# A gated streaming encoder layer on eight cores: the last output panel in two parts of 176 and 88 tokens

## The chip, the cores and the metric

The kernel runs on the 8 cores of one Trainium2 chip. Each core computes its own share of the tokens, and no core waits for another. The metric is the device time of the slowest core in microseconds: the median of three runs before the change is 353.38 us (353.09 to 353.56).

## The reference, cut to what matters

One layer of a trunk with four branches. The change concerns only its last three lines: the output projection, the RMS norm of y over the 1024 channels, and the residual sum.

```python
def rmsnorm(x, g):
    r = lax.rsqrt(jnp.mean(xf * xf, axis=-1, keepdims=True) + EPS)
    return (xf * r).astype(x.dtype) * g

    merged = gates[:, :, 0] * (out_a @ w_branch[l, 0])
    ...
    y = merged @ w_out[l]
    x = x + rmsnorm(y, g_post[l])
```

## The kernel before

Channels lie on the 128 partitions, in 8 groups (`KT` = 8) for the 1024 channels; tokens lie along the free axis. A core has `W` = 264 tokens of its own (8 of the sample, 256 of the prompt). The work is a list of 106 units (`UNITS`), most of them one panel: 128 output channels for all tokens of the core. All engines walk the same list; an engine's program is written out in its own function, and counters (semaphores) between them set the order. A weight panel of 128 x 1024 values is loaded by SyncE into one of 7 slots; ScalarE makes its rounded high part, VectorE the low part, and TensorE multiplies high by high, high by low and low by high (`panel`, line 1069: 8 values of k, 3 matmuls each, 24 in all, in a four-byte type of one pass). Results go to one of 8 PSUM banks, handed out in turn by `take` and `take_side` when the program is built.

The last eight units are ("O", 0, 0) to ("O", 0, 7), the columns of w_out. For each of them, ScalarE squares the panel out of its bank (`y_sq`, line 610), VectorE adds the square to `x_sum` (line 953) and scales the panel by g_post into `yg` (line 955). The sum over the partitions is a product with ones, for three tiles of 88 tokens (`token_squares`, lines 1017 to 1023); it is of a full f32 type and takes two passes a matmul, so six passes in all. The sum of the first seven panels ("Y0") is put in ahead of the last k of the last panel; that of the last panel's square ("Y") follows the panel. VectorE adds the two (line 988), GpSimd takes the power of -1/2 (line 419, one column for each tile), VectorE spreads it onto a diagonal (line 659), and TensorE multiplies ones by the diagonal so that every partition has the root of every token (`spread`, "YB", line 1042).

With it the tail of the program makes x + yg * root in five parts of one or two channel groups (`Y_PARTS`). For the first three, VectorE multiplies (line 998) and GpSimd adds (line 479); for the last two VectorE does both, with a drain between them (lines 1001 and 1003). SyncE stores the parts in the order 0, 1, 3, 2, 4 (line 407). Each store has one run of 264 tokens, 1056 bytes, for each partition and channel group. The program ends when all five have landed.

Of the kernel before, what the change touches and what calls it, by code (L numbers as in the profile page):

```python
# [111 lines left out]
for _u, (_n, _ph, _i) in enumerate(UNITS):  # L112
    _conv = CONV_STEPS[0] <= _u <= CONV_STEPS[-1]
    if _u == CONV_STEPS[0]:
        CONV_USES = [_taken[b] for b in CONV_BANKS]
        for _b in CONV_BANKS:
            _taken[_b] += 1
    if _u in PRODUCT_AT:
        take_side(f"P{PRODUCT_AT[_u]}")
    if _n == "AZ":  # L120
        take_side(f"X{_i}")
    for _job, _at in (("MEAN", CENTRE_AT), ("VAR", VAR_AT), ("VB", SCALE_AT)):
        if _u == _at:
# [16 lines left out]
    if _u == NU - 1:  # L140
        take_side("Y0")
    UNIT_DONE.append(_done)
take_side("Y")
take_side("YB")


SIG = {x: n for n, x in enumerate(x for x in UNITS if x[0] in ("BB", "CZ", "AZ", "DZ", "BZ") or (x[0] == "G" and x[1] < 3))}
# [51 lines left out]
def build(nc, x_t, xc_t, w_all, cols, bs_rows, lnv_rows, ws_t, pool_w, y_t, states_out, v_s):  # L199
# [130 lines left out]
    def free(key):  # L330
        return acc_free[BANK[key]]
# [21 lines left out]
              (lnv, lnv_rows.partition_broadcast(P))]  # L353


    POW = {n: i + 1 for i, n in enumerate(["R", "V", "VAR", "Y"])}
    POW_DIAG = {n: i + 1 for i, n in enumerate(["R", "VAR", "Y"])}

    block = nc.Block()
    blk = block.__enter__()  # L360
# [2 lines left out]
    def _(sp):  # L363
# [50 lines left out]
    def _(pool):  # L414
# [28 lines left out]
        for u, (name, ph, i) in enumerate(UNITS):  # L443
# [27 lines left out]
                split_low(item)  # L471
            for item in SPLITS.get(u, ()) if u == AT["BR", 3, KT // 2 - 1] else ():
                split_low(item)
        power("Y", W)

        for n in range(Y_POOL):
            pool.wait_ge(y_scaled, n + 1)
            m = slice(*Y_PARTS[n])
            pool.tensor_tensor(x[:, m, OWN:NB], x[:, m, OWN:NB], yg[:, m, :], ALU.add).then_inc(y_ready[n], 1)

    @blk.scalar
    def _(act):
# [77 lines left out]
        for u, (name, ph, i) in enumerate(UNITS):  # L560
# [30 lines left out]
            elif name in ("CZ", "AZ", "DZ", "BZ"):  # L591
                act.wait_ge(acc_done, DONE[key])
                sigmoid(key, bank(key), W).then_inc(sig_ready, 1)
            elif (name, ph) == ("G", 3):
                act.wait_ge(acc_done, DONE[key])
                if i == 0:
                    act.wait_ge(states_ready, 1)
                    act.wait_ge(v_stored, 16)
                act.activation(gate3[:, i, :], bank(key), ACT.Sigmoid,
                               bias=c1("b_gate", BRANCHES[ph] * KT + i)).then_inc(gate3_ready, 1)  # L600
                act.drain().then_inc(free(key), 1)
            elif name == "G":
                act.wait_ge(acc_done, DONE[key])
                sigmoid(key, bank(key), W, c1("b_gate", BRANCHES[ph] * KT + i)).then_inc(sig_ready, 1)
                act.drain().then_inc(free(key), 1)
            elif name == "O":
                act.wait_ge(acc_done, DONE[key])
                if i >= 2:
                    act.wait_ge(y_sq_used, i - 1)
                act.activation(y_sq[:, i % 2, :], bank(key), ACT.Square).then_inc(y_squared, 1)  # L610
            tap_products(u)
            if u == SQUARE_AT - 1:

# [10 lines left out]
                split_high(item)  # L624
            for item in SPLITS.get(u, ()) if u == AT["BR", 3, KT // 2 - 1] else ():
                split_high(item)

    @blk.vector
    def _(dve):
# [20 lines left out]
        def square_mean(job, n):  # L650

            add_eps(job, n)
            dve.drain().then_inc(pow_in, 1)  # L653

        def diagonals(job, n):

# [170 lines left out]
        for u, (name, ph, i) in enumerate(UNITS):  # L827
# [115 lines left out]
            elif name == "O":  # L943
# [11 lines left out]
                dve.tensor_scalar(yg[:, i, :], bank(key), c1("g_post", i), None, ALU.mult).then_inc(free(key), 1)  # L955

            conv_taps(u)
            if u == SUM_AT:
# [24 lines left out]
                dve.tensor_tensor(ln_y, ln_y, ln_sig[:, :, :], ALU.mult)  # L983
                dve.drain()

        nt, m = token_tiles(W)
        dve.wait_ge(side_done, SIDE["Y"] + 1)
        dve.tensor_tensor(r_in[0:m, 0:nt], bank("Y")[0:m, 0:nt], r_in[0:m, 0:nt], ALU.add).then_inc(pow_in, 1)
        diagonals("Y", W)
        dve.wait_ge(side_done, SIDE["YB"] + 1)  # L990
        spare = [b for b in range(BANKS) if b != BANK["YB"]]
        two = next(b for b in spare if b + 1 in spare)
        one = next(b for b in spare if b not in (two, two + 1))
        for n, part_ in enumerate(Y_PARTS):
            m, k = slice(*part_), part_[1] - part_[0]
            spread_bank = bank("YB").unsqueeze(1).to_broadcast([P, k, W])
            if n < Y_POOL:
                dve.tensor_tensor(yg[:, m, :], yg[:, m, :], spread_bank, ALU.mult).then_inc(y_scaled, 1)
            else:
                scaled_y = acc[:, two:two + 2, 0:W] if k == 2 else acc[:, one:one + 1, 0:W]  # L1000
                dve.tensor_tensor(scaled_y, yg[:, m, :], spread_bank, ALU.mult)
                dve.drain()
                dve.tensor_tensor(x[:, m, OWN:NB], x[:, m, OWN:NB], scaled_y, ALU.add).then_inc(y_ready[n], 1)

    @blk.tensor
    def _(pe):
# [10 lines left out]
        def token_squares(job, summed, count, mean, n, src=x_sum):  # L1017

            bank_free(job)
            pe.wait_ge(summed, count)  # L1020
            nt, m = token_tiles(n)
            for t in range(nt):
                ins = pe.matmul(bank(job)[0:m, t:t + 1], src[:, t * m:(t + 1) * m], mean[:, 0:1], start=True, stop=True)  # L1023
            ins.then_inc(side_done, 1)

        def all_squares():

# [111 lines left out]
        for u, (name, ph, i) in enumerate(UNITS):  # L1139
# [25 lines left out]
            elif name == "O":  # L1165
                def before(k):
                    if i == 0:
                        pe.wait_ge(res_lo_done, SPLIT["merged", k] + 1)
                    if i == KT - 1 and k == KT - 1:

                        token_squares("Y0", y_sq_used, KT - 1, ones_dm, W)

                if i == 0:
                    panel((name, ph, 0), s, 0, KT, mg_hi, mg_lo, 0, W, before, range(0, LATE))
                    pe.wait_ge(w_lo_done, u - HALVED + 2)
                    for ks in (range(0, LATE), range(LATE, KT)):
                        if ks.start:
                            panel((name, ph, 0), s, 0, KT, mg_hi, mg_lo, 0, W, before, ks)
                        panel((name, ph, 1), (u + 1) % SLOTS, 0, KT, mg_hi, mg_lo, 0, W, None, ks)
                elif i > 1:  # L1180
# [117 lines left out]
```

## Time and profile before

| | |
|---|---|
| median of three runs | 353.38 us (353.09 to 353.56) |
| the profiled execution, as recorded | 353.31 us |
| span of its slowest core (core 5), first to last instruction | 351.5 us |
| spans of the eight cores | 349.6 to 351.5 us |
| busy: TensorE, VectorE, ScalarE, GpSimd | 95%, 79%, 60%, 15% |
| read from HBM, written | 57.83 MB, 1.40 MB |

The profile comes from one execution, and its times count from the first instruction of the core. PE is TensorE's matmuls and PEld its weight loads, DVE is VectorE, ACT ScalarE, POOL GpSimd, SP SyncE; a q behind a name is the engine's sequencer. A line such as L1079 is a line of the kernel, which can be that of a helper. Durations of matmuls are from issue to their modelled end and overlap, so what one costs is read from the distance of starts.

### The profile page before, as it was taken

How to read it: one execution, taken by the hardware profiler on the slowest of the kernel's cores; microseconds unless marked ns; L12 is line 12 of the kernel's file. 1: busy time of each engine (PE TensorE's matmuls, PEld its weight loads, DVE VectorE, ACT ScalarE, POOL GpSimd, SP SyncE). 2: the span in 40 equal slices, each digit the busy share in tenths (PEclk: the TensorE clock that was granted, in tenths of full speed). 3: DMA queues.
4: the chain of work that ended last, by engine and by line, in shares of the span. 5: the costliest groups of instructions: out<-in, count | busy, mean ns of one | idle time of the engine just before them, and what ended most of it. 6: DMA issues, size and time to landing. Idle time of an engine off the chain costs nothing.

```text
span 351.5 us, 6752 instructions; the slowest of 8 cores (349.6 to 351.5 us)
## 1 busy us (share of the span) xinstructions
PE 334.9 (95%) x2586; PEld 328.8 (94%) x2586; DVE 276.5 (79%) x415; ACT 209.7 (60%) x359; POOL 51.7 (15%) x57
## 2 busy tenths in 40 slices
PE   6999899999999999999999999999989999999970
PEld 6899788999999999999999999999989999999960
DVE  2858988898976987779988988999987557886424
ACT  3954275454543878858657888888864647555100
POOL 0011341223331100000002000000000002363003
PEclk9899999999999999999999999999999999999995
DMA  6999334554443565555555565555554545553003
GB/s 163 328 315 274 134 119 125 176 179 156 147 157 144 179 195 181 181 180 180 178 182 182 183 201 182 179 178 179 181 184 146 183 156 181 176 185 116 0 0 124
DMA packets 18208, 59.66 MB, mean 170 GB/s; under 512 B 1984, under 2 KB 3392, under 8 KB 18176
## 3 DMA queue, kind: packets, MB, share of 16 engines
q1 hardware_dynamic: 18176, 59.24, 52.3%
q8 instruction: 20, 0.33, 0.4%
q14 instruction: 12, 0.10, 0.1%
HBM read 57.83 MB, written 1.40 MB: 168 GB/s over the span
## 4 chain that ended last, share of the span: by engine, by line
PE 89%; DVE 5%; DMA 2%; DVEq 1%; issue 1%; SPq 0%; ACT 0%; POOL 0%
PE acc L1079 81%; PE acc L1097 3%; DMA xa<-in_x_t 2%; DVE w_lo L634 1%; DVE xs L813 1%; PE acc L1133 1%; PE acc L1060 1%; PE acc L1042 1%; PE acc L1115 1%; PE acc L1111 1%; PE acc L1049 0%; DVE h_lo L819 0%; PE acc L1023 0%; PE acc L1033 0%; PE acc L1058 0%
## 5 line engine op out<-in xcount | busy, mean ns | idle before, releaser
L1079 PE MATMUL acc<-h_hi,w_hi 128*128 128x264 f32 (+2 forms) x544 | 156.0, 287 | 0.9 <-DVEq L732 0.9
L1079 PE MATMUL acc<-h_hi,w_lo 128*128 128x264 f32 (+2 forms) x544 | 155.2, 285 | 0.0
L1079 PE MATMUL acc<-h_lo,w_hi 128*128 128x264 f32 (+2 forms) x544 | 155.2, 285 | 0.0
L634 DVE TENSOR_TENSOR w_lo<-w_raw,w_hi 128x1024 fp32r<-128x1024 f32 x102 | 128.1, 1263 | 12.1 <-ACT w_hi L489 3.3
L489 ACT ACTIVATE w_hi<-w_raw 128x1024 fp32r<-128x1024 f32 x102 | 107.2, 1055 | 36.2 <-DMA w_raw<-in_w_all 32.7
L1079 PEld LDWEIGHTS acc<-h_hi,w_hi 128*128 128x128 f32 x544 | 102.3, 188 | 1.2 <-issue 1.1
L1079 PEld LDWEIGHTS acc<-h_lo,w_hi 128*128 128x128 f32 x544 | 102.4, 188 | 0.1
L1079 PEld LDWEIGHTS acc<-h_hi,w_lo 128*128 128x128 f32 x544 | 102.3, 188 | 0.0
L523 ACT ACTIVATE tap<-glu,col 128x256 f32<-128x256 f32 x120 | 51.0, 497 | 1.3
L728 DVE TENSOR_TENSOR acc<-acc,tap 128x1024 f32<-128x1024 f32 x29 | 35.6, 1226 | 3.7 <-ACT tap L523 2.6
L1079 PE MATMUL acc<-out_hi,w_lo 128*128 128x264 f32 x128 | 36.3, 284 | 0.0
L1079 PE MATMUL acc<-out_hi,w_hi 128*128 128x264 f32 x128 | 36.2, 283 | 0.0
L1079 PE MATMUL acc<-out_lo,w_hi 128*128 128x264 f32 x128 | 36.2, 283 | 0.0
L433 POOL TENSOR_TENSOR out_lo<-res,out_hi 128x264 fp32r<-128x264 f32 x16 | 17.2, 1076 | 112.5 <-ACT out_hi L511 112.5
L1079 PE MATMUL acc<-xg_hi,w_hi 128*128 128x324 f32 x64 | 21.5, 336 | 3.8 <-DVEq L669 1.7
L1079 PEld LDWEIGHTS acc<-out_hi,w_hi 128*128 128x128 f32 x128 | 24.1, 188 | 0.0
L1079 PEld LDWEIGHTS acc<-out_lo,w_hi 128*128 128x128 f32 x128 | 24.0, 188 | 0.0
L1079 PEld LDWEIGHTS acc<-out_hi,w_lo 128*128 128x128 f32 x128 | 24.0, 188 | 0.0
L419 POOL TENSOR_TENSOR r_col<-r_in,nhalf 88x3 f32<-88x3 f32 (+1 forms) x3 | 2.7, 905 | 125.0 <-DVEq L653 103.8
L1079 PE MATMUL acc<-xg_lo,w_hi 128*128 128x324 f32 x64 | 20.2, 316 | 0.0
L1079 PE MATMUL acc<-xg_hi,w_lo 128*128 128x324 f32 x64 | 20.2, 316 | 0.0
L1079 PE MATMUL acc<-mg_hi,w_hi 128*128 128x264 f32 x64 | 18.3, 286 | 0.0
(152 smaller groups left out, 404.9 us busy)
## 6 DMA issues: line engine op xcount, KB each, us to landing
w_raw<-in_w_all SPq DMA_DIRECT2D x102, 512.0 KB, 3.4
w_raw<-in_w_all SPq DMA_DIRECT2D x4, 256.0 KB, 7.6
xa<-in_x_t SPq DMA_DIRECT2D x3, 325.0 KB, 7.4
out_y_t<-xa SPq DMA_DIRECT2D x3, 264.0 KB, 2.5
lnv<-in_lnv_rows SPq DMA_DIRECT2D x1, 512.0 KB, 8.8
col<-in_cols SPq DMA_DIRECT2D x1, 370.0 KB, 10.4
xa<-in_x_t SPq DMA_DIRECT2D x2, 162.5 KB, 4.5
bsx<-in_bs_rows SPq DMA_DIRECT2D x1, 272.0 KB, 7.1
```

Of the source, the lines that this page charges most:

```text
L433: pool.tensor_tensor(lo[:, c, :], src, f(hi)[:, c, :], ALU.subtract).then_inc(res_lo_done, 1)
L489: act.activation(w_hi[s][:, :], w_raw[s][:, :], ACT.Copy).then_inc(w_hi_done, 1)
L523: ins = act.activation(tap[:, t % 2, c, :], glu[:, c, at:at + PT], ACT.Copy, scale=c1("conv_w", c * CK + t))
L634: dve.tensor_tensor(w_lo[s][:, :], w_raw[s][:, :], f(w_hi[s]), ALU.subtract).then_inc(w_lo_done, 1)
L728: dve.tensor_tensor(dst, conv_ps, tap[:, t % 2, :, :], ALU.add).then_inc(tap_used, 1)
L813: dve.scalar_tensor_tensor(xs[:, k, own], x[:, k, :], xa[:, k, 0:1], r_bc[:, own], ALU.mult, ALU.mult).then_inc(xs_ready, 1)
L1042: pe.matmul(bank(job, n), ones[0:m, :], diag[0:m, 0:n], start=True, stop=True).then_inc(side_done, 1)
L1060: ins = pe.matmul(out[:, ST + t * P:ST + (t + 1) * P], v_n[:, t, head], ws[:, c, :], start=True, stop=True)
L1079: ins = pe.matmul(bank(key, n), wt[s][:, wk], part[:, k, c0:c0 + n], start=(k == 0 and m == 0), stop=(k == nk - 1 and m == 2))
L1097: ins = pe.matmul(bank(key, WB), part[:, 2 * r + kk, cols_], wt[s][:, wk], start=(r == 0 and kk == 0 and m == 0), stop=(last and kk == 1 a ...
L1111: pe.matmul(bank(key, WB)[0:DEC, :], h_chunk[:, k, 0:DEC], w_lo[s][:, wk], start=False, stop=False)
L1115: ins = pe.matmul(bank(key, WB), h_chunk[:, k, :], w_hi[s][:, wk], start=(k == 0), stop=(k == KT - 1))
```

## The change

The last panel becomes two: the first 176 tokens (head, in the old bank) and the last 88 (tail, in a bank of its own, "O_TAIL"), each with its own 24 matmuls over the same weights. The products for the norm are split likewise. "Y0" now stands ahead of k = 1 of the tail, and the head's own sum of squares ("Y_HEAD", two tiles) ahead of k = 5; the tail's ("Y_TAIL", one tile) follows the panel, and then the two products with diagonals, "S_HEAD" and "S_TAIL". GpSimd takes two powers, VectorE makes two diagonals. The final sum is made in six parts, each of 352 columns: four channel pairs of the head, two channel quadruples of the tail. GpSimd adds three of them. Four stores are issued by SyncE in the order 0, 3, 1, 4, and two, those of the tail, by ScalarE in the order 2, 5.

```diff
+TILE = 88
+HEAD_T, TAIL_T = slice(0, 2 * TILE), slice(2 * TILE, 3 * TILE)
-Y_PARTS = [(0, 2), (2, 4), (4, 5), (5, 7), (7, 8)]
+Y_PARTS = [(HEAD_T, 0, 2), (HEAD_T, 2, 4), (TAIL_T, 0, 4), (HEAD_T, 4, 6), (HEAD_T, 6, 8), (TAIL_T, 4, 8)]
 Y_POOL = 3
-Y_STORES = (0, 1, 3, 2, 4)
+Y_STORES_SP, Y_STORES_ACT = (0, 3, 1, 4), (2, 5)
...
# SyncE (ScalarE the same at its end, with Y_STORES_ACT)
-        for n in Y_STORES:
-            m = slice(*Y_PARTS[n])
+        for n in Y_STORES_SP:
+            t, a, b = Y_PARTS[n]
             sp.wait_ge(y_ready[n], 1)
-            sp.dma_start(y_t[:, m, :], x[:, m, OWN:NB]).then_inc(stored, 16)
+            sp.dma_start(y_t[:, a:b, t], x[:, a:b, OWN:NB][:, :, t]).then_inc(stored, 16)
...
# GpSimd
-        power("Y", W)
+        inverse_root("Y_HEAD", r_col[0:TILE, 0:2], r_in[0:TILE, 0:2])
+        inverse_root("Y_TAIL", r_col[0:TILE, 2:3], r_in[0:TILE, 2:3])
...
# ScalarE
-                act.activation(y_sq[:, i % 2, :], bank(key), ACT.Square).then_inc(y_squared, 1)
+                if i < KT - 1:
+                    act.activation(y_sq[:, i % 2, :], bank(key), ACT.Square).then_inc(y_squared, 1)
+                else:
+                    act.activation(y_sq[:, i % 2, HEAD_T], bank(key, 2 * TILE), ACT.Square).then_inc(y_squared, 1)
+                    act.wait_ge(acc_done, DONE["O_TAIL"])
+                    act.activation(y_sq[:, i % 2, TAIL_T], bank("O_TAIL", TILE), ACT.Square).then_inc(y_squared, 1)
...
# VectorE
+        dve.wait_ge(side_done, SIDE["Y_HEAD"] + 1)
+        dve.tensor_tensor(r_in[0:TILE, 0:2], bank("Y_HEAD")[0:TILE, 0:2], r_in[0:TILE, 0:2], ALU.add).then_inc(pow_in, 1)
+        y_diagonals("Y_HEAD", 0, 2)
+        dve.wait_ge(side_done, SIDE["Y_TAIL"] + 1)
+        dve.tensor_tensor(r_in[0:TILE, 2:3], bank("Y_TAIL")[0:TILE, 0:1], r_in[0:TILE, 2:3], ALU.add).then_inc(pow_in, 1)
+        dve.tensor_scalar(yg[:, KT - 1, TAIL_T], bank("O_TAIL", TILE), c1("g_post", KT - 1), None, ALU.mult)
+        y_diagonals("Y_TAIL", 2, 1)
...
+        def scaled_part(n):
+            t, a, b = Y_PARTS[n]
+            job, width = ("S_HEAD", 2 * TILE) if t is HEAD_T else ("S_TAIL", TILE)
+            root = bank(job, width).unsqueeze(1).to_broadcast([P, b - a, width])
+            dve.wait_ge(side_done, SIDE[job] + 1)
             if n < Y_POOL:
-                dve.tensor_tensor(yg[:, m, :], yg[:, m, :], spread_bank, ALU.mult).then_inc(y_scaled, 1)
+                dve.tensor_tensor(yg[:, a:b, t], yg[:, a:b, t], root, ALU.mult).then_inc(y_scaled, 1)
             else:
...
+                dve.tensor_tensor(scaled_y, yg[:, a:b, t], root, ALU.mult)
+                dve.drain()
+                dve.tensor_tensor(xo, xo, scaled_y, ALU.add).then_inc(y_ready[n], 1)
+
+        scaled_part(0)
+        scaled_part(1)
+        scaled_part(3)
+        scaled_part(2)
+        scaled_part(4)
+        scaled_part(5)
...
# TensorE
+                def in_tail(k):
+                    if k == 1:
                         token_squares("Y0", y_sq_used, KT - 1, ones_dm, W)
+                    if k == 5:
+                        token_squares("Y_HEAD", y_squared, KT, ones_dm, 2 * TILE, y_sq[:, (KT - 1) % 2, :])
...
+                elif i == KT - 1:
+                    panel((name, ph, i), s, 0, KT, mg_hi, mg_lo, 0, 2 * TILE)
+                    panel("O_TAIL", s, 0, KT, mg_hi, mg_lo, 2 * TILE, TILE, in_tail)
...
-        token_squares("Y", y_squared, KT, ones_dm, W, y_sq[:, (KT - 1) % 2, :])
-        spread("YB", "Y", W)
+        token_squares("Y_TAIL", y_squared, KT + 1, ones_dm, TILE, y_sq[:, (KT - 1) % 2, :], 2)
+        y_spread("S_HEAD", "Y_HEAD", HEAD_T)
+        y_spread("S_TAIL", "Y_TAIL", TAIL_T)
```

## Rows read from the trace of the kernel before

**Rows 1.** The page's first line, and the last chain's shares by engine.

```profile
span 351.5 us, 6752 instructions; the slowest of 8 cores (349.6 to 351.5 us)
...
PE 89%; DVE 5%; DMA 2%; DVEq 1%; issue 1%; SPq 0%; ACT 0%; POOL 0%
```

**Rows 2.** The last chain in order of time: start us, us, who, tile, line.

```profile
267.06 0.45 PE acc L1015 x2
...
286.01 52.22 PE acc L1079 x429
338.23 0.40 PE acc L1023 x6
338.62 0.48 PE acc L1079 x3
...
339.12 0.40 ACT y_sq L610
...
339.66 0.61 PE acc L1023 x6
...
340.53 0.85 POOL r_col L419
...
341.41 0.44 DVE diag L659
...
341.99 1.24 PE acc L1042 x2
...
343.25 0.70 DVE yg L998
...
346.66 0.45 issue
347.11 0.43 DVE xa L1003
```

**Rows 3.** Timeline of TensorE, matmuls of 512 columns: start us, us, engine, line.

```profile
45.45 0.39 PE L1097 MATMUL acc<-w_hi,h_hi 128*128 128x512 f32 x1
...
46.85 0.40 PE L1097 MATMUL acc<-w_hi,h_hi 128*128 128x512 f32 x1
```

**Rows 4.** Weight loads: two of the timeline, then the panels' group (us, mean ns).

```profile
89.45 0.52 PEld L1060 LDWEIGHTS acc<-ws,v_n 128*128 128x128 f32 x4
...
339.63 0.54 PEld L1023 LDWEIGHTS acc<-ones_dm,y_sq 128*88 128x88 f32 x6 [0.75 <-issue]
...
L1079 PEld LDWEIGHTS acc<-mg_hi,w_hi 128*128 128x128 f32 x50 | 9.4, 188 | 0.0
```

**Rows 5.** Busy us of PE, PEld, DVE, ACT, POOL by stretch; then PEclk, DMA.

```profile
340.50:341.00 0.50, 0.00 (x0) 0.00 (x0) 0.00 (x0) 0.00 (x0) 0.47 (x1) 1.00 0.00 0
341.00:341.50 0.50, 0.00 (x0) 0.00 (x0) 0.09 (x1) 0.00 (x0) 0.38 (x1) 0.56 0.00 0
```

**Rows 6.** VectorE's products and GpSimd's sums: ns min/median/max; VectorE's timeline last.

```profile
L998 DVE TENSOR_TENSOR yg<-yg,acc x3: 420/696/705, 343.2 to 344.5; 128x528 f32<-128x528 f32 x2, 128x264 f32<-128x264 f32 x1
...
L479 POOL TENSOR_TENSOR xa<-xa,yg x3: 743/1210/1212, 344.0 to 346.4; 128x528 f32<-128x528 f32 x2, 128x264 f32<-128x264 f32 x1
...
343.25 1.66 DVE L998 TENSOR_TENSOR yg<-yg,acc 128x528 f32<-128x528 f32 x3 [1.40 <-PE acc L1042]
```

**Rows 7.** The line of the stores: ns min/median/max, first and last start; landing.

```profile
L407 SPq DMA_DIRECT2D out_y_t<-xa x5: 389/467/540, 345.3 to 347.9; - x5
...
DMA to landing us min/median/max: 2.4/2.7/3.2
```

**Rows 8.** DMA view of 345.0 to 351.5, 40 slices; queue: packets, MB, share.

```profile
GB/s 0 0 0 0 0 0 6 208 364 357 370 280 78 0 175 351 312 338 371 325 375 292 344 312 312 325 377 351 312 78 26 20 19 19 7 0 0 0 0 0
...
q1 hardware_dynamic: 1104, 1.08, 48.7%
q14 instruction: 1, 0.01, 0.3%
```

**Rows 9.** The same of 225 to 245, weight panels.

```profile
q1 hardware_dynamic: 960, 3.49, 55.1%
```

More of the change, by code:

```diff
@@ L140 @@
     if _u == NU - 1:
+        _done += 1
+        take("O_TAIL")
+        DONE["O_TAIL"] = _done
         take_side("Y0")
+        take_side("Y_HEAD")
     UNIT_DONE.append(_done)
-take_side("Y")
-take_side("YB")
+for _job in ("Y_TAIL", "S_HEAD", "S_TAIL"):
+    take_side(_job)
 SIG = {x: n for n, x in enumerate(x for x in UNITS if x[0] in ("BB", "CZ", "AZ", "DZ", "BZ") or (x[0] == "G" and x[1] < 3))}
@@ L353, in build @@
               (lnv, lnv_rows.partition_broadcast(P))]
-    POW = {n: i + 1 for i, n in enumerate(["R", "V", "VAR", "Y"])}
-    POW_DIAG = {n: i + 1 for i, n in enumerate(["R", "VAR", "Y"])}
+    POW = {n: i + 1 for i, n in enumerate(["R", "V", "VAR", "Y_HEAD", "Y_TAIL"])}
+    POW_DIAG = {n: i + 1 for i, n in enumerate(["R", "VAR", "Y_HEAD", "Y_TAIL"])}
     block = nc.Block()
@@ L626, in _ @@
                 split_high(item)
+        for n in Y_STORES_ACT:
+            t, a, b = Y_PARTS[n]
+            act.wait_ge(y_ready[n], 1)
+            act.dma_start(y_t[:, a:b, t], x[:, a:b, OWN:NB][:, :, t]).then_inc(stored, 16)
     @blk.vector
@@ L653, in square_mean, with y_diagonals @@
             dve.drain().then_inc(pow_in, 1)
+        def y_diagonals(job, t0, nt):
+            dve.wait_ge(pow_done, POW[job])
+            m = TILE
+            dve.tensor_tensor(diag[0:m, t0 * m:(t0 + nt) * m].rearrange("p (t q) -> p t q", q=m),
+                              ident[0:m, 0:m].unsqueeze(1).to_broadcast([m, nt, m]),
+                              r_col[0:m, t0:t0 + nt].unsqueeze(2).to_broadcast([m, nt, m]), ALU.mult).then_inc(diag_ready, 1)
         def diagonals(job, n):
@@ L954, in _ @@
                 dve.drain().then_inc(y_sq_used, 1)
-                dve.tensor_scalar(yg[:, i, :], bank(key), c1("g_post", i), None, ALU.mult).then_inc(free(key), 1)
+                own = slice(0, W) if i < KT - 1 else HEAD_T
+                dve.tensor_scalar(yg[:, i, own], bank(key, own.stop), c1("g_post", i), None, ALU.mult).then_inc(free(key), 1)
             conv_taps(u)
@@ L984, in _ @@
                 dve.drain()
[L986 to L996, printed above, removed]
+        dve.wait_ge(side_done, SIDE["Y_HEAD"] + 1)
@@ new lines, in _ @@
+        dve.tensor_tensor(r_in[0:TILE, 0:2], bank("Y_HEAD")[0:TILE, 0:2], r_in[0:TILE, 0:2], ALU.add).then_inc(pow_in, 1)
[4 more added lines that the diff above has]
+        y_diagonals("Y_TAIL", 2, 1)
+        busy = {BANK[key] for key in ("S_HEAD", "S_TAIL", "O_TAIL", ("O", 0, KT - 1))}
@@ L997, in _ @@
+        spare = [b for b in range(BANKS) if b not in busy]
+        def scaled_part(n):
+            t, a, b = Y_PARTS[n]
+            job, width = ("S_HEAD", 2 * TILE) if t is HEAD_T else ("S_TAIL", TILE)
+            root = bank(job, width).unsqueeze(1).to_broadcast([P, b - a, width])
+            dve.wait_ge(side_done, SIDE[job] + 1)
             if n < Y_POOL:
-                dve.tensor_tensor(yg[:, m, :], yg[:, m, :], spread_bank, ALU.mult).then_inc(y_scaled, 1)
+                dve.tensor_tensor(yg[:, a:b, t], yg[:, a:b, t], root, ALU.mult).then_inc(y_scaled, 1)
@@ L999, in _ @@
             else:
-                scaled_y = acc[:, two:two + 2, 0:W] if k == 2 else acc[:, one:one + 1, 0:W]
-                dve.tensor_tensor(scaled_y, yg[:, m, :], spread_bank, ALU.mult)
+                scaled_y = acc[:, spare[n - Y_POOL], 0:(b - a) * width].rearrange("p (m t) -> p m t", t=width)
+                xo = x[:, a:b, OWN:NB][:, :, t]
+                dve.tensor_tensor(scaled_y, yg[:, a:b, t], root, ALU.mult)
                 dve.drain()
-                dve.tensor_tensor(x[:, m, OWN:NB], x[:, m, OWN:NB], scaled_y, ALU.add).then_inc(y_ready[n], 1)
+                dve.tensor_tensor(xo, xo, scaled_y, ALU.add).then_inc(y_ready[n], 1)
@@ L1015, in channel_mean, with token_squares @@
             pe.matmul(bank(job, n), mean[:, :], x_sum[:, 0:n], start=True, stop=True).then_inc(side_done, 1)
-        def token_squares(job, summed, count, mean, n, src=x_sum):
+        def token_squares(job, summed, count, mean, n, src=x_sum, t0=0):
             bank_free(job)
@@ L1022, in token_squares, with y_spread @@
             for t in range(nt):
-                ins = pe.matmul(bank(job)[0:m, t:t + 1], src[:, t * m:(t + 1) * m], mean[:, 0:1], start=True, stop=True)
+                ins = pe.matmul(bank(job)[0:m, t:t + 1], src[:, (t0 + t) * m:(t0 + t + 1) * m], mean[:, 0:1],
+                                start=True, stop=True)
             ins.then_inc(side_done, 1)
+        def y_spread(job, of, t):
+            bank_free(job)
+            pe.wait_ge(diag_ready, POW_DIAG[of])
+            n = t.stop - t.start
+            pe.matmul(bank(job, n), ones[0:TILE, :], diag[0:TILE, t], start=True, stop=True).then_inc(side_done, 1)
         def all_squares():
```

8 lines of the change are left out of this document (4 added, 4 removed).

## The prediction

> **What bounds the kernel now.** I read the page's first line and its chain by engine first [rows 1]: TensorE has 89% of the path. Then I read the chain in order of time [rows 2]. TensorE runs the panels without a stop to 339.10 us; from there the chain changes engine at every step, over ScalarE, TensorE, GpSimd, VectorE and TensorE again to the first product of y with its root at 343.25, then VectorE alone to 347.54, then the stores to the end at 351.5. So the last 12.4 us are a serial tail, and the change lies wholly in it and in the last panel. Third I read what a matmul costs: 429 panel matmuls of 264 columns take 52.22 us, 0.122 us each [rows 2]; six steps of 512 columns take 1.40 us, 0.233 us each [rows 3]. By these two, 0.45 ns a column is the pace of the columns. Weights have a pace of their own [rows 4]: four loads of 128 columns take 0.52 us with 0.19 us for one, so they follow each other every 0.11 us, though their matmuls have 128 columns; six loads of 88 columns follow each other every 0.076 us although their matmuls have one column. At 264 columns the load is just hidden.
>
> **The change part by part.** Times are those of this execution: span 351.5, recorded time 353.31, so 1.8 us lie around the span, and it is 0.07 under the median 353.38.
>
> The panel. Before, 24 matmuls x 0.122 = 2.92 us, with the six passes of the sum of squares (0.40) among them. After, 24 matmuls of 176 columns and 24 of 88. The columns alone would ask 0.082 and 0.043 us, but each has its own weight load: I take 0.11 for both [rows 4], 48 x 0.11 = 5.28. The six passes stay, now early in the tail panel. The head's own four passes are new before k = 5: 4 x 0.076 = 0.30. Together +2.66 us: the panel's end goes from 339.10 to 341.76. Bounds of the pace: 0.107 at the low end of the loads, and 0.122, the row of 264 columns, on the high side of the likely; +0.6 us at that end. The panel starts at 338.23 - 21 x 0.122 = 335.67 [rows 2]. Its waits are free: the head ends near 338.4, its square is done on ScalarE near 338.8 and is asked for near 340.4; the sum over the first seven panels is asked for at 338.6, later than now.
>
> A rule of columns alone stands against this. By the Trainium skill (TensorE: Matmul & The Clock Gate, "Back-to-back issue gap") an isolated matmul takes N / 2.4 + 2.5 ns, which would be 76 and 39 ns, some 2.8 us for the 48. By that the panel costs nothing more; what rows of the columns give for the same case is the fourth rival below.
>
> The tail's norm. Before, 339.10 to 343.25 = 4.15 us [rows 2]. After, for the 88 tokens only: the square shrinks from 0.39 (a third of the columns; between 0 and 0.26 less, I take 0.15); two passes instead of six, -0.31; r_in, GpSimd's power with its hops (0.85 for three columns; for two or one I take the same) stay, and VectorE's scaling of the tail's y lies beside that 0.85 (its operations of 264 columns take 0.42 to 0.44, so one of 88 can't fill it); the diagonal shrinks from 0.44, by 176 columns x 1.06 ns (VectorE's slope, 0.70 against 0.42 us for 528 and 264 columns [rows 6]) = -0.19. TensorE's product with the diagonal and both hops, 341.85 to 343.25 = 1.40, leave the path: VectorE goes from the tail's diagonal straight to head parts. The cover: the head's squares are in near 340.7, its root near 341.8, its diagonal near 342.15. TensorE takes the tail's two passes first (from about 342.2), then the head's product, at half clock some 0.9 us: ready near 343.4, before the 343.86 at which it is wanted. The cover is 0.4 us thick; if it is gone, up to that much comes back. The tail's product is wanted 1.9 us later and is ready near 344.8. Together -2.05. But the queue of VectorE has the tail's diagonal ahead of all head parts, so these wait for the tail's power on GpSimd: the head's early root brings the first part forward by nothing. It starts at 343.25 + 2.66 - 2.05 = 343.86.
>
> The parts. Before: three products for GpSimd and two pairs on VectorE, 4.29 us. In it is one stop of 0.45 us "issue" before the last instruction [rows 2], where the first such pair has 0.09. After: six parts of 352 columns, three of them pairs, nine instructions. One takes 0.42 + 88 x 1.06 ns = 0.51; the next starts 0.62 - 0.19 = 0.43 after the last [rows 6], within a pair 0.60 (it drains first). In order: five steps of 0.43, three of 0.60, and 0.51 = 4.46. The stop: none to three times; I keep one, +0.36. 4.82 - 4.29 = +0.53. The last part is ready at 348.68 instead of 347.54. GpSimd's three additions of 352 columns (0.74 + 88 x 1.78 ns = 0.90 each) are done at 347.24.
>
> The stores. Before, the last is issued at 347.9 though its part was ready at 347.54, as SyncE is busy 0.5 us with each [rows 7]. After, it goes on ScalarE's queue, which holds only store 2 before it and nothing behind: -0.35. No row shows a DMA of ScalarE; I price it as one of SyncE's. From issue to first bytes 0.85 us (345.27 to 346.1) and from last bytes to landing 0.5 us (350.6 to 351.1) [rows 7, 8]. In between, before: 2.4 us of traffic at 300 to 370 GB/s, then 0.7 us at 20 GB/s, which is one engine of 16 (1056 bytes in 46 ns, from 48.7% of 6.5 us x 16 over 1104 packets), beside one packet of instructions in the window [rows 8]. After: head stores 16 packets per engine of 704 bytes, tail stores 32 of 352 bytes. No row has such packets. Time goes with bytes: 3.49 MB in 960 packets take 184 ns each [rows 9], 1.08 MB in 1104 take 46 [rows 8], both 0.05 ns a byte. This gives 31 and, at the least, 16 ns; the other end is 46 ns, as for the packet of 1056 bytes. I take 20, near the rule of bytes. Stores 2 and 4 start to move near 348.15 and take 32 x 20 + 16 x 31 = 1.14 us, to 349.3. Store 5 is issued at 348.7, moves from 349.55 for 0.64 us, then the lagging engine's 0.7 and 0.5 for the landing: 351.4, 2.7 after its issue against 3.2: -0.5. At 46 ns it waits for the others until 350.35 and moves 1.47: +1.6 us.
>
> The Trainium skill (DMA: Bandwidth & Descriptors, "Specifications") asks at least 512 B for line rate, with read-modify-write below it. Every tail store is below it, so by this rule its packets cost more than their bytes ask; that is the second rival.
>
> **Sum.** +2.66 - 2.05 + 0.53 - 0.35 - 0.5 = +0.3: 353.31 + 0.3 = 353.6 us. The gain of the split is paid for by the second set of weight loads.
>
> **The rivals.** First, faster: the 0.7 us of the single late engine goes, and the 0.36 stop with it. For it: both hang on what the engines fetch or issue at that instant (one instruction packet in the window, an idle time with no releaser), and the instruction streams change. Against: all eight cores end alike. 353.6 - 0.7 - 0.36 = 352.5; it decides if the last store lands under 2.2 us after issue. 12%.
> Second, slower: small packets cost by their number, 46 ns. Place: the two tail stores. It decides above about 27 ns, from where it and the 0.3 of the sum are over 0.7 us. For it: small writes that fill no whole row of y_t; against: the proportion in [rows 8, 9]. 353.6 + 1.6 = 355.2. 20%.
> Third, slower: matmuls under 264 columns of this type fall to the pace of the plain f32 one, 0.45 us for 264 columns [rows 2], 1.7 ns a column: 0.30 and 0.15 us instead of 0.11, 24 x (0.19 + 0.04) = +5.5: 359. No row has this type under 264 columns. Against: only f32 shows two records for each matmul. 7%.
> Fourth, faster: the loads of this type hide at 176 and 88 columns, and the pace is that of the columns: 24 x (0.082 + 0.043) = 3.0 instead of 5.28: 351.3. Against: its loads last 188 ns, like those that set the pace [rows 4]. 6%.
> Fifth, slower: the granted clock falls inside the tail panel. Now it falls near 341.0, 1.9 us after the last panel matmul [rows 5], and was at 1 as long as panels ran. At half clock a load could take up to twice 0.11: up to +2.6, about 355 if it falls midway. 7%.
>
> **How the numbers follow.** The rest, 48%, is the forecast, 353.6, with its own range 352.9 to 354.3 (pace 0.107 to 0.122, stop none to twice, cover 0.4). About 0.2%, 0.7 us, is what a measurement of this kernel can tell from no change: 352.7 to 354.1. Of the forecast's 48%, 38 lie within, 9 above and 1 below; of the first rival's 12%, 5 lie within; of the second's 20%, 2. Faster 0.14, same 0.45, slower 0.41. The range takes in the first and second rivals and part of the fifth and leaves the third and fourth out: 352.4 to 355.4.
>
> **What would show each step.** The panel: starts of the 176- and 88-column matmuls 0.11 us apart and an end near 341.8; 0.08 and 0.04 or 0.3 and 0.15 mean a rival. The cover: no wait of VectorE for the head's product. The order: the first head part right behind the tail's diagonal, at about 343.9, though the head's root came 1.5 us before. Parts: 4.5 to 4.9 us. The last store: issued within 0.1 us of its part, landed 2.7 us later; share of the queue over packets gives their cost. What would make it wrong most: the cost of 352-byte packets, then the matmul's pace.

## The result and the profile after

The changed kernel takes 354.18 us (353.94 to 354.74, 10 runs), the kernel before beside it 353.22 us; the ratio is 1.0031, 95% interval 1.0022 to 1.0040. That is +1.1 us by the ratio (+1.0 by the medians), where +0.3 was forecast. The profiled execution of the changed kernel took 354.07 us with a span of 352.3, against 353.31 and 351.5.

The page's first line and the last chain's shares by engine, to be read against [rows 1]:

```profile
span 352.3 us, 6815 instructions; the slowest of 8 cores (349.5 to 352.3 us)
...
PE 89%; DVE 5%; DMA 2%; DVEq 1%; issue 1%; SPq 0%; ACT 0%; POOL 0%
```

The shares are the same. The chain of the changed kernel in order of time (start us, us, who, tile, line), against [rows 2]:

```profile
337.89 0.63 PE acc L1126 x6
338.52 0.43 PE acc L1062 x6
338.95 1.38 PE acc L1126 x12
340.33 0.28 PE acc L1062 x4
340.61 1.31 PE acc L1126 x9
341.92 0.02 issue
341.94 0.25 ACT y_sq L624
342.19 0.14 issue
342.33 0.44 PE acc L1062 x2
342.77 0.02 issue
342.79 0.16 DVE r_in L1018
342.95 0.07 issue
343.02 0.56 POOL r_col L426
343.58 0.02 issue
343.60 0.24 DVE diag L678
...
346.62 0.07 issue
346.70 0.52 DVE xa L1035
347.22 0.44 DVEq L1034
347.66 0.07 issue
347.73 0.52 DVE xa L1035
```

The last panel ends at 341.92 instead of 339.10, the long walk over the engines is short, and no product of TensorE with a diagonal stands in it. VectorE's timeline (start us, us, line, shapes; idle before in brackets) shows the first part right behind the tail's diagonal:

```profile
343.60 0.24 DVE L678 TENSOR_TENSOR diag<-col,r_col 88x88 f32<-88x88 f32 x1 [0.44 <-POOL r_col L426]
343.77 0.94 DVE L1029 TENSOR_TENSOR yg<-yg,acc 128x352 f32<-128x352 f32 x2
```

It starts at 343.77 (343.86 was forecast), and the last part is done at 348.25. The stores' two lines (ns min/median/max, first and last start; landing), against [rows 7]:

```profile
L414 SPq DMA_DIRECT2D out_y_t<-xa x4: 404/484/1304, 345.3 to 347.6; - x4
...
DMA to landing us min/median/max: 2.5/3.0/3.6
...
L645 ACTq DMA_DIRECT2D out_y_t<-xa x2: 379/410/442, 347.2 to 348.3; - x2
...
DMA to landing us min/median/max: 3.2/3.4/3.6
```

The last store is issued at 348.3, at once, but lands 3.6 us later, where 2.7 was forecast. One of SyncE's issues lasted 1.3 us; in the lines of before, none took over 0.54. The DMA view of 345.0 to 352.5 in 40 slices, against [rows 8]:

```profile
GB/s 0 0 0 87 0 0 150 310 274 162 8 19 45 53 270 255 225 331 300 293 269 257 302 312 344 319 274 248 257 253 209 53 19 2 0 0 0 0 0 0
...
q1 hardware_dynamic: 1088, 0.72, 33.2%
q10 hardware_dynamic: 1056, 0.36, 20.7%
q8 instruction: 1, 0.02, 0.8%
q14 instruction: 1, 0.01, 0.7%
```

There is a hole behind the first store's traffic, under SyncE's long issue, and then all others in one stretch at 209 to 344 GB/s. The single engine at 20 GB/s that ended the kernel before is nearly gone.

One core is not the eight. I measured the same phases on every core of every run. "Panel" goes from the start of ScalarE's square of the seventh panel, which stands where TensorE begins the last one, to the start of the last square; "norm" from there to the first part, "landing" from the last issue to the last landing. The last column is the whole way from the first of these instants to the end of the core, which comes 0.4 us behind the last landing. Median of the cores, and the range:

```
                      panel             norm        parts  ready->issue  landing           whole way
before                3.42              4.12 (3.58) 4.29   0.39          3.30 (3.20-3.98)  15.84
after                 6.07 (6.07-6.56)  1.83 (1.69) 4.48   0.03          3.25 (3.03-3.60)  16.12
after, a second run   6.10 (6.07-6.64)  1.83 (1.69) 4.48   0.03          3.35 (3.00-3.69)  16.34
```

(In brackets under norm: cores where the clock was still full for the squares.) By the median core the change costs +0.3 us, the size that was forecast. The time is that of the slowest core, and between the slowest cores of these two executions the whole way grows by 0.85 (15.82 on core 5 before, 16.67 on core 4 after): the changed kernel has a spread in the panel (three cores of eight lose 0.2 to 0.5 us) that the kernel before doesn't have, and core 4, the slowest, is one of the three.

### The profile page after: what moved, and what is told of

It reads as the page before. It is cut to its first block, busy times and chain, and to the rows that moved or that the text cites. A ratio compares the mean times of both kernels' runs of the same rounds, so it can differ in the third digit from the quotient of the medians.

```text
span 352.3 us, 6815 instructions; the slowest of 8 cores (349.5 to 352.3 us)
## 1 busy us (share of the span) xinstructions
PE 338.4 (96%) x2612; PEld 332.2 (94%) x2612; DVE 277.6 (79%) x420; ACT 209.8 (60%) x360; POOL 52.5 (15%) x58
## 3 DMA queue, kind: packets, MB, share of 16 engines
q10 hardware_dynamic: 1056, 0.36, 0.4%
## 4 chain that ended last, share of the span: by engine, by line
PE 89%; DVE 5%; DMA 2%; DVEq 1%; issue 1%; SPq 0%; ACT 0%; POOL 0%
PE acc L1126 82%; PE acc L1144 3%; DMA xa<-in_x_t 2%; DVE w_lo L653 1%; DVE xs L840 1%; PE acc L1180 1%; PE acc L1107 1%; PE acc L1162 1%; PE acc L1158 1%; DVE xa L1035 0%; PE acc L1062 0%; PE acc L1096 0%; DVE h_lo L846 0%; DVEq L1034 0%; PE acc L1080 0%
## 5 line engine op out<-in xcount | busy, mean ns | idle before, releaser
L426 POOL TENSOR_TENSOR r_col<-r_in,nhalf 97x4 f32<-97x4 f32 (+3 forms) x4 | 3.1, 781 | 126.7 <-DVEq L672 103.6
L509 ACT ACTIVATE sig<-acc,col 128x264 f32<-128x264 f32 x24 | 11.3, 471 | 15.6 <-PE acc L1126 15.6
L1126 PE MATMUL acc<-mg_hi,w_lo 128*128 128x264 f32 (+2 forms) x72 | 20.5, 285 | 0.0
L1126 PE MATMUL acc<-mg_lo,w_hi 128*128 128x264 f32 (+2 forms) x72 | 20.5, 284 | 0.0
```

What stands on the lines that cost most here:

```text
L509: return act.activation(sig[:, SIG[key] % SIGS, 0:n], src, ACT.Sigmoid, bias=bias)
L1126: ins = pe.matmul(bank(key, n), wt[s][:, wk], part[:, k, c0:c0 + n], start=(k == 0 and m == 0), stop=(k == nk - 1 and m == 2))
```

## The experiments

Each was run beside the kernel before; ratios are to it, with their 95% intervals. Two of the three groups ran on chips where the kernel before itself took 354.4 us, so ratios and phases decide, not the bare time.

**The panel's split alone** (one bank, same norm, parts and stores):

```diff
-                elif i > 1:
+                elif 1 < i < KT - 1:
                     panel((name, ph, i), s, 0, KT, mg_hi, mg_lo, 0, W, before)
+                elif i == KT - 1:
+                    panel((name, ph, i), s, 0, KT, mg_hi, mg_lo, 0, 176, done=False)
+                    panel((name, ph, i), s, 0, KT, mg_hi, mg_lo, 176, 88, before, at=176)
```

> The kernel before with one edit: the last panel's 24 matmuls of 264 columns become 24 of 176 and 24 of 88 into the same bank. Norm, parts and stores are those of before. My theory, a weight load of 0.11 us sets the pace of each of the 48: the panel grows by 48 x 0.111 - 24 x 0.122 = 2.4 us, nothing hides it, so 353.2 + 2.4 = 355.6 us, with ScalarE's last square 2.4 us later against its sixth. Rival, the pace is that of the columns (0.082 and 0.043 us): no growth, 353.3 us. Rival, the clock: on cores where the granted clock falls in the second half the panel grows by up to 0.5 more, and the slowest core is one of them: 355.9.

Measured: ratio 1.0107 (1.0085 to 1.0130), +3.8 us. The panel takes 5.76 us on six cores, +2.34, which is the forecast's +2.66 less the head's four passes (0.30), as they are not in it; 5.88 and 6.07 on two. The norm's walk takes 4.53 on five cores, as more of it runs at the lower clock. The whole way of the median core is 18.59, +2.75; that is under the interval's low end of +3.0 us, and what the rest of the +3.8 is stays open. A matmul of 88 columns costs the same as one of 176, 0.11 us from start to start, and neither follows its columns: this is the load's pace. The fourth and the third rival fall. TensorE's timeline of the changed kernel says it line by line (start us, us; starts 0.11 apart, then the clock falls and they go to 0.21):

```profile
340.80 0.29 PE L1126 MATMUL acc<-mg_hi,w_hi 128*128 128x88 f32 x1
340.92 0.29 PE L1126 MATMUL acc<-mg_lo,w_hi 128*128 128x88 f32 x1
341.03 0.29 PE L1126 MATMUL acc<-mg_hi,w_lo 128*128 128x88 f32 x1
341.14 0.34 PE L1126 MATMUL acc<-mg_hi,w_hi 128*128 128x88 f32 x1
341.27 0.42 PE L1126 MATMUL acc<-mg_lo,w_hi 128*128 128x88 f32 x1
341.48 0.42 PE L1126 MATMUL acc<-mg_hi,w_lo 128*128 128x88 f32 x1
```

**Two queues in the kernel before** (stores 2 and 4 moved to ScalarE):

```diff
-Y_STORES = (0, 1, 3, 2, 4)
+Y_STORES, Y_STORES_ACT = (0, 1, 3), (2, 4)
```

> The kernel before with one edit: its stores 2 and 4 are issued by ScalarE instead of SyncE. My theory: the last store is issued 0.35 us earlier, right behind its part, and lands that much earlier: 352.9 us. Rival, the transfers of all five stores run back to back and set the landing whatever the issue is: 353.2 us, with issue to landing longer by what the issue is earlier.

Measured: ratio 1.0022 (0.9994 to 1.0050). The last part's wait for its issue fell from 0.39 to 0.03 us, and issue to landing grew from 3.30 to 3.59. The earlier issue bought next to nothing. Two readings fit: the store waits for those ahead of it, or for an engine that carries a packet of instructions, which starts 0.8 to 0.9 us behind the last part in both kernels. This run doesn't tell them apart. My term of -0.35 was right as a step and worth little.

**Parts and stores alone** (whole panel, whole norm, the six parts and two queues of the change):

```diff
-Y_PARTS = [(0, 2), (2, 4), (4, 5), (5, 7), (7, 8)]
+Y_PARTS = [(HEAD_T, 0, 2), (HEAD_T, 2, 4), (TAIL_T, 0, 4), (HEAD_T, 4, 6), (HEAD_T, 6, 8), (TAIL_T, 4, 8)]
...
-Y_STORES = (0, 1, 3, 2, 4)
+Y_STORES_SP, Y_STORES_ACT = (0, 3, 1, 4), (2, 5)
```

> The kernel before with the second half of the change alone: panel and norm whole, the final sum in the six parts of 352 columns (four of the head, two of the tail) and six stores on two queues. My theory: the parts take 4.48 us instead of 4.29, the last store is issued 0.36 us earlier behind its part, and issue to landing stays near 3.25 us: -0.2, 353.0 us. Rival, the stores of 704 and 352 bytes a run are what made the changed kernel slower than my sum: about +0.7, 353.9 us.

Measured: ratio 1.0003 (0.9985 to 1.0022). The time can't be told from that of the kernel before. The parts take 4.85 us and hold the stop that I had kept (forecast 4.82); with the change's norm ahead of them they take 4.48, and the stop is gone. Landing: 2.93 us, between the 2.7 of the forecast and the 3.25 of the changed kernel. SyncE's longest issue is 0.50.

**The head's root early.** The head's squares are asked for at k = 2 of the tail's panel and its product with the diagonal at k = 7; VectorE scales the first head parts before it turns to the tail's sum:

```diff
-                    if k == 5:
+                    if k == 2:
                         token_squares("Y_HEAD", y_squared, KT, ones_dm, 2 * TILE, y_sq[:, (KT - 1) % 2, :])
+                    if k == 7:
+                        y_spread("S_HEAD", "Y_HEAD", HEAD_T)
```

> The changed kernel with the head's root used as soon as it can be: the head's sum of squares goes ahead of k = 2 of the tail panel, its product with the diagonal ahead of k = 7, and VectorE makes parts 0, 1 and 3 while the tail's norm is still under way (GpSimd adds part 0 before the tail's power). My theory, the head's root was ready in the changed kernel but waited behind the tail's diagonal in VectorE's queue: three parts, 1.9 us, leave the path, the product put into the panel gives 0.3 back: 354.2 - 1.6 = 352.6 us. Rival, the stores' traffic sets the end and takes the gain: the last store's issue to landing grows, 353.6 us or more. Rival, the clock: more gaps in TensorE's work let the granted clock fall earlier and the tail panel grow by over 0.5: 353.1 us.

Measured: ratio 0.9986 (0.9960 to 1.0013), not the gain that was expected. The first part now starts 0.3 to 0.5 us before the tail's square. But only two cores keep a panel of 6.4 us; the others take 6.7 to 7.7. The windows of core 3 (busy us and count of PE, PEld, DVE, ACT and POOL, then the granted clock) show it at half clock through the tail's panel:

```profile
339.50:340.00 0.50, 0.50 (x4) 0.50 (x4) 0.00 (x0) 0.00 (x0) 0.00 (x0) 0.50 0.00 0
340.00:340.50 0.50, 0.50 (x4) 0.50 (x4) 0.00 (x0) 0.00 (x0) 0.00 (x0) 0.50 0.00 0
340.50:341.00 0.50, 0.50 (x3) 0.50 (x3) 0.00 (x0) 0.00 (x0) 0.00 (x0) 0.50 0.00 0
```

Four matmuls in 0.5 us, though TensorE had no idle time ahead of it. So the change leaves the head's early root unused behind the tail in VectorE's queue; taking it forward shortens the way by 0.8 us on the two cores with a full clock (15.02 and 15.03 us), and the clock takes that back on the others.

**The changed kernel a second time, in a new group**, for the spread of its phases (no edit).

> The changed kernel itself, beside the kernel before and the three kernels below on one chip. My theory: the tail of the program (from ScalarE's square of panel 6 to the end) takes 16.1 us on a core whose granted clock holds through the panel and up to 0.5 more where it falls in it, against 15.8 before: slower by 0.3 to 1 us, ratio 1.001 to 1.003. Rival: the stores make it slower by more than the panel, and issue to landing is over 3.5 us on all cores.

Measured: ratio 1.0031 (1.0019 to 1.0043), and again three cores with 6.26 to 6.64 in the panel; a fourth has 6.13.

**A wide tail.** The tail's 24 matmuls stream 240 columns, of which only the last 88 are read:

```diff
-                    panel("O_TAIL", s, 0, KT, mg_hi, mg_lo, 2 * TILE, TILE, in_tail)
+                    panel("O_TAIL", s, 0, KT, mg_hi, mg_lo, W - WIDE, WIDE, in_tail)
```

> The changed kernel with one size changed: the tail panel's 24 matmuls take the last 240 tokens instead of the last 88, into the tail's own bank, and only the last 88 results are read. Theory, the weight load sets the pace: 240 columns cost 24 x 0.111 us like 88, within 0.1 us for the panel. Rival, the pace is that of the columns: 24 x (0.111 - 0.043) = 1.6 us more if the narrow ones had run at it. For the clock, two theories: either it falls in the panel because TensorE streams few columns in the tail, then with 240 columns it holds on all eight cores to the panel's end, the panel from ScalarE's sixth square is 6.05 us everywhere instead of 6.04 to 6.5, and the time is 0.2 to 0.5 us under the changed kernel's; or it falls whatever is streamed, then one to three of eight cores still show a longer panel.

Measured: ratio 1.0014 (1.0002 to 1.0025). The panel takes 6.21 us on all eight cores, 0.14 over the 6.07 of a full clock with 88 columns, and the norm 1.69 on all. The windows of its slowest core, same columns:

```profile
340.00:340.50 0.50, 0.50 (x7) 0.50 (x6) 0.16 (x1) 0.00 (x0) 0.06 (x1) 1.00 0.00 0
340.50:341.00 0.50, 0.50 (x6) 0.50 (x6) 0.00 (x0) 0.00 (x0) 0.50 (x1) 1.00 0.00 0
341.00:341.50 0.50, 0.28 (x3) 0.09 (x1) 0.33 (x1) 0.18 (x1) 0.13 (x1) 1.00 0.00 0
```

and of the changed kernel:

```profile
340.50:341.00 0.50, 0.50 (x7) 0.50 (x7) 0.16 (x1) 0.00 (x0) 0.12 (x1) 1.00 0.00 0
341.00:341.50 0.50, 0.50 (x6) 0.50 (x5) 0.00 (x0) 0.00 (x0) 0.50 (x1) 0.73 0.00 0
341.50:342.00 0.50, 0.40 (x2) 0.25 (x2) 0.34 (x1) 0.06 (x1) 0.07 (x1) 0.50 0.00 0
```

The columns that nobody reads remove the fall inside the panel on every core. The instant of the fall shows how: against the start of the last square it comes 1.5 to 4.1 us later on the cores of the kernel before, between 1.4 us earlier and 1.5 us later in the two runs of the change, and 2.0 to 5.0 us later here. Which cores lose time, and how much, goes with that instant: 0.49 us where the fall is 1.2 ahead, 0.21 where it is 0.6 ahead. The time went from 354.41 to 353.84 in the same group, ratio 1.0014 against 1.0031: about 0.6 of the 1.1 us, with intervals that still touch (1.0025 and 1.0019). In the profiled execution four cores landed in 3.55 to 3.82, so that the longest whole way (16.65) is no shorter than the change's (16.66): the gain in time stands on the ratios alone. The mechanism is the fifth rival's, shown by its removal; its size is known no better than that.

**Both: head's root early, wide tail.**

> The kernel with the early root of the head (e6), with the tail panel of 240 columns. In e6 the panel took 6.4 us on three cores and 6.7 to 7.7 on five, where the granted clock fell in it. If the narrow tail makes the clock fall, it is now 6.4 to 6.5 on all cores, the time from the sixth square to the end is 15.0 us against 15.8 before, and the kernel takes 353.2 - 0.8 - 0.2 = 352.3 us, the fastest of all. If the clock falls whatever is streamed, the panel stays at 6.4 to 7.7 and the time at that of e6, within 0.3 us of before.

Measured: ratio 0.9984 (0.9976 to 0.9993), faster than both kernels, though by 0.6 us and not the 0.9 that was expected. Panel 6.53 on all cores, the parts begin 0.33 before the tail's square and last 5.52, landing 2.54 to 2.81, the whole way 15.09.

**Stores of whole rows** in the changed kernel. The sums go to a tile of their own in which a partition's 352 values lie together, and the output is laid out by parts, which the host puts back in order outside the timed kernel:

```diff
-            sp.dma_start(y_t[:, a:b, t], x[:, a:b, OWN:NB][:, :, t]).then_inc(stored, 16)
+            sp.dma_start(y_t[:, n, :], yo[:, n, :]).then_inc(stored, 16)
```

> The changed kernel with each of the six parts written to a tile of its own and stored as one run of 1408 bytes a partition (the output is laid out by parts; 128 runs a store instead of 256 or 512). Theory, the time of the stores goes with bytes and with when SyncE and ScalarE issue them: landing 0 to 0.3 us earlier, 353.9 to 354.2 us. Rival, the number of runs is what makes the last store take 3.0 to 3.6 us from issue to landing where I had 2.7: it falls to about 2.6 us and the time by 0.6 us or more.

Measured: ratio 1.0011 (0.9992 to 1.0030). Issue to landing 2.00 to 2.28 us, where the changed kernel has 3.03 to 3.60; the whole way 15.03 (16.12). The number of the runs, their length and the output's layout change together here. SyncE's long issue is still there (0.66 to 1.14 us on seven cores), and so is the clock's fall (6.48 and 6.58 on two, 6.18 on a third).

**Whole rows in the kernel before** (its five stores, 128 runs each of 2112 or 1056 bytes; `yo` as above):

```diff
-            sp.dma_start(y_t[:, m, :], x[:, m, OWN:NB]).then_inc(stored, 16)
+            sp.dma_start(y_t[:, m, :], yo[:, m, :]).then_inc(stored, 16)
```

> The kernel before, with one thing altered: the five parts of the last sum are written to a tile of their own in which a partition's rows lie together, so that each of the five stores has 128 runs of 2112 or 1056 bytes in place of 256 or 128 runs of 1056; norm, panel and parts as before. Theory (the number of runs sets the time from a store's issue to its landing): 3.2 to 3.4 us become 2.1 to 2.6, the total falls by 0.8 to 1.0, 352.3 to 352.6 us. Rival (the 0.7 us by which one engine was late in the kernel before is the instruction fetch of 8192 bytes, which this edit leaves where it is): issue to landing stays over 3.0 and the time is 353.1 to 353.4 us.

Measured: ratio 0.9989 (0.9962 to 1.0016). Issue to landing 3.10 to 3.33, hardly less than before; the whole way 15.59 against 15.84. The rival held: here something else than the number of runs ends the kernel. The DMA view of 345 to 353:

```profile
GB/s 0 0 0 0 42 359 391 422 138 0 74 380 401 380 370 432 370 312 354 359 354 217 26 21 26 21 0 0 0 0 0 0 0 0 0 0 0 0 0 0
```

The single engine at 21 to 26 GB/s stands there for 0.8 us, as in [rows 8].

**All together: early root, wide tail, whole rows.**

> Three edits on the changed kernel: the head's root and its product run while TensorE is in the tail's panel, the tail's panel has 240 columns of which 88 are used, and each of the six stores has 128 runs of 1408 bytes. Without the last edit this ran at 352.79 us, with 2.54 to 2.81 us from the last issue to the landing. Theory (number of runs): 2.0 to 2.3, so 352.2 to 352.4 us, and faster than both kernels by 0.25% and more. Rival (the other edits had already spread the stores, and nothing of the landing is left to take): 352.7 to 352.8 us.

Measured: ratio 0.9957 (0.9929 to 0.9985), 0.5 to 2.5 us faster than the kernel before. The whole way takes 14.48 us, 1.36 less than before and 0.6 less than without whole rows: the shortest of all. Landing is 1.97 to 2.01 on seven cores and 2.84 on the eighth. DMA views, first core 7 (346 to 353), one of the seven:

```profile
GB/s 105 354 394 177 272 338 306 97 56 314 338 274 65 8 24 209 378 362 97 0 0 0 0 145 370 370 322 346 338 161 8 0 0 0 0 0 0 0 0 0
```

then core 1 (344 to 350.5), the eighth:

```profile
GB/s 373 174 284 329 312 156 17 234 329 413 165 9 17 26 225 381 347 96 0 0 9 9 26 286 364 364 321 355 338 174 35 26 17 26 9 0 0 0 0 0
...
q8 instruction: 1, 0.02, 1.8%
q14 instruction: 1, 0.01, 0.8%
```

The late engine is back on core 1 alone. I measured it by the last landing against the third last: 0.82 us there, at most 0.06 on the seven others. And core 1 alone has an instruction packet of 16384 bytes (q8) among its stores, at 345.52 for 1.85 us, 1.8 us before the last issue; the others had theirs 7.9 us and more before it, or after the landing. The same stands in the early root's run: core 3 alone has that packet 1.9 us before the last issue, and it alone is late, by 0.88 us (the others at most 0.09). In the kernel before, and with its whole rows, the packet of 8192 bytes (q14) moves 0.43 to 0.53 us behind the last issue on all eight cores, and all eight are late, by 0.55 to 0.79; where it lasted longest in the kernel before (1.28 and 1.62 us, cores 0 and 1), the landing took longest (3.67 and 3.98).

**Wide tail and whole rows in the changed kernel.**

> The changed kernel with the tail's panel at 240 columns (353.84 us by itself) and six stores of 128 runs of 1408 bytes (353.28 us by itself, where three cores lost up to 0.5 us to the clock in the tail's panel). Theory (the two causes add): panel 6.18 on every core, issue to landing 2.0 to 2.3 instead of 3.05 to 3.82, so 352.6 to 352.9 us. Rival (the slowest core is slow by something else, as SyncE's long issue): 353.2 to 353.4 us.

Measured: ratio 0.9970 (0.9948 to 0.9993). Panel 6.21 and norm 1.69 on all cores, landing 1.99 to 2.72, the whole way 15.17: 0.67 less than before. The two causes add, and with both taken away the change is faster than the kernel before. Against the kernel before with whole rows too (0.9989) the gain of this run (0.9970) and of the last one (0.9957) is not clear of the intervals.

**All six stores on SyncE** in the changed kernel:

```diff
-Y_STORES_SP, Y_STORES_ACT = (0, 3, 1, 4), (2, 5)
+Y_STORES_SP, Y_STORES_ACT = (0, 3, 1, 2, 4, 5), ()
```

> The changed kernel with all six stores on SyncE. By my prediction's term the last issue then waits 0.35 us for the issue before it, and the time is 354.5 to 354.6 us. By what the kernel before with two queues showed (an earlier issue only waits for the transfers ahead of it) the landing stands where it was, 354.0 to 354.3 us. Rival (one queue keeps its stores in order and SyncE's long issue is paid in line): 354.9 us and more.

Measured: ratio 1.0005 (0.9980 to 1.0031): the time can't place it. By phases the last part waits 0.03 to 1.13 us for its issue and then lands in 3.00 to 3.40; the whole way 16.49 against 16.12 and 16.34. One core (6) pays a SyncE issue of 1.90 us in line. By the whole way the second queue is worth 0.15 to 0.4 us; the time doesn't show it.

## Why the prediction was right, and where it missed

The sign was right, and the time lies in the range; the size was low: +0.3 against +1.1. A change too small to be told from none had the larger chance (0.45, against 0.41 for slower), and slower is what came. Step by step, core 4 of the changed kernel against [rows 2, 7]:

- **Panel, +2.66.** Right in its mechanism and size: 6.07 against 3.42 on five cores is +2.65. The pace of 0.11 for both widths is what the timeline shows. The Trainium skill (TensorE: Matmul & The Clock Gate, "Back-to-back issue gap") has 39 ns by its formula for an isolated matmul of 88 columns, and says that in a stream the load and the matmul set the spacing together. The formula is not this case, as this trace has 111 ns at 88 and at 176 columns; that the load has its part in the spacing agrees with the trace.
- **The clock, left to the fifth rival at 7%.** This is the first step that failed: "the granted clock falls inside the tail panel" came true, on three cores of eight, late and not midway, and it cost them 0.2 to 0.5 us and not up to 2.6. Because the slowest core sets the time, it costs about 0.6 us of it (wide tail; the intervals touch). I had treated it as a whole case with a big price, not as a small price on a part of the cores.
- **Norm, -2.05.** Measured 1.85 (341.92 to 343.77) against 4.15, -2.30. The mis-sized term is GpSimd's power: 0.55 us for one column and 0.69 for two, not 0.85 for any number. The cover held on its thin edge: the head's product was ready at 343.56 (342.62 and 0.94), the first part began at 343.77. That the head's early root brings nothing was right, and the early root shows what lay unused.
- **Parts, +0.53.** Measured +0.19: the arithmetic without a stop (4.46) was right (4.48), the stop kept was not there. With the old norm ahead of it, it is.
- **Issue, -0.35.** Measured -0.36, 0.39 to 0.03, but it gave next to nothing, as the kernel before with two queues shows.
- **Issue to landing, -0.5.** The second step that failed: 3.60 on core 4 and 3.25 at the median, against 2.7. Packets are one reason. From the DMA view, 20.7% of 7.5 us x 16 over 1056 is 23.5 ns for a packet of 352 bytes (20 taken), and 33.2% over 1088 is 36.6, some 39 without the 64 small ones, for 704 bytes (31 taken): 2.1 instead of 1.8 us for stores 2, 4 and 5 together, +0.35. So the second rival's price of 46 ns is false, its direction true. The Trainium skill (DMA: Bandwidth & Descriptors, "Specifications") wants 512 bytes and more for the full rate. This trace agrees in direction, as 352 bytes would be 15 ns by bytes alone, one third of 46; but at 704 bytes, above that bound, a packet also costs more than its bytes (39 against 31). The other reason, by the match of instants and not by a test, is the instruction packet. The first rival's condition came about (the fetch moved ahead of the last stores, since the streams changed), but a part of its 0.7 us came back as SyncE's long issue or as a late engine (0.15 to 0.52 us).

So the sum on core 4 is: panel +2.66 and clock +0.3, norm -2.30, parts +0.19, issue -0.36, landing +0.4: +0.9 (span, less 0.1 by which the core arrived sooner: +0.8). The forecast's +0.3 is what the median core shows, and that is luck: there the landing is 3.25 against 3.30, where -0.5 was forecast, and the miss of 0.45 cancelled with the power's and the stop's 0.6 us, which the forecast had too high.

Shown by experiments: the load's pace, that the clock falls inside the panel with narrow matmuls and not with wide ones, the whole rows (about 0.55 us with the stores apart, 1.1 with them in a row), and that an earlier issue is worth next to nothing there. That the fall costs 0.6 us of the time is likely and not clear of the intervals. That the late engine is the one that carries the instruction packet rests on the match of cores and instants, not on a run that moved the packet alone. Not tried: moving the packet by itself. Why the clock falls at another instant on each core stays open.

## What to carry to other kernels

Splitting a panel costs its weight loads a second time, here at 176 and at 88 columns alike; 48 loads at 0.11 us and the head's own passes set a price of 2.7 us, which the shorter norm (-2.3) did not quite pay. A small price on a few cores is a full price for a program whose time is the slowest core's: estimate the chance that any of eight pays it. If the last store ends the kernel, try one run for each partition and look for what else moves at that instant (one run alone took 0.15 us off the landing of the kernel before, and 1.1 off that of the changed one). If matmuls get narrow near the end, look at the granted clock before counting the idle columns as free.

## What the runs showed of the hardware

- TensorE without a gap, at the pace of its loads, but with 88 columns a matmul, lost its full clock in the panel: 3 of 8 cores in both runs of the change (and a fourth by 0.06 us in the second), 3 of 8 with whole rows and with one queue, 2 of 8 with the split alone, 6 of 8 with the head's product inside it. With 240 columns at 0.117 us from start to start (24 matmuls for 0.14 us more), none of 32 cores in four kernels did.
- SyncE's issue of a store, 0.33 to 0.60 us elsewhere, lasted 0.66 to 1.9 us in 41 cases, and each of them ended 0.13 to 0.18 us behind the end of an instruction packet of 8192 bytes, or 0.36 to 0.43 behind one of 16384. On core 4 the issue ran from 345.78 to 347.09, the larger packet from 345.73 to 346.69. This fits a wait of SyncE for its own instructions; no run tested it. By itself it does not set the end: cores 0, 3 and 6 of the second run had no long issue and landed in 3.62 to 3.69, with the packet 1.5 us before the last issue; with the packet 2.0 before it and an issue under 1.0, nine of ten cores of the two runs landed in 3.0 to 3.3.
- Where an instruction packet of 8192 bytes moved within 0.9 us of the last issue (all 40 cores of five kernels), or one of 16384 bytes 1.8 or 1.9 us ahead of it (two cores), the last landing came 0.43 to 1.0 us behind the third last. In one kernel (early root, wide tail) three cores ended 0.33 late with the packet of 8192 bytes 3 us before the last issue, as on their neighbours that were not late; they stay unexplained.
- Runs of 352 bytes cost 23.5 ns each, 704 bytes some 39, 1056 bytes 46, and one run of 1408 bytes a partition brought the landing from 2.54 to 1.98 us where only one store was queued ahead.
